# Sparse attention in two walks over the heads by token range, with the last block's selection beside the first walk and its weights normalised by GpSimd

## The chip, the cores and the metric

The kernel runs on one core of one Trainium2 chip. The metric is the device time of one execution in microseconds (us). Five engines run their own instruction streams and meet at semaphores: PE (TensorE, matmuls and transposes; PEld is its weight load), DVE (VectorE), ACT (ScalarE), POOL (GpSimd) and SP (SyncE, which issues the weight transfers here).

## The reference

A two-part network over 512 tokens of 1024 channels, all in float32: a block with stick-breaking attention and a state-space branch, then two layers with an RWKV time mix, a sparse attention, and convolutional feed-forward parts. The change touches the sparse attention alone. Cut to what matters:

```python
def dsa_attention(x, ...):
    # c_q, c_kv, k_idx, w_idx: low-rank projections of x, normalised
    def block(args):                      # 4 blocks of 128 queries
        s_idx = einsum('bthd,bsd->bths', qi_b, k_idx)
        score = einsum('bths,bth->bts', relu(s_idx), wi_b)
        score = where(causal, score, -inf)
        _, sel = top_k(score, 128)        # of up to 512 keys
        q_abs = einsum('bthd,hdc->bthc', q_b, w_uk)
        logits = einsum('bthc,btkc->bhtk', q_abs, kv_sel) * qk_scale
        logits = logits + bias_of_distance[head]
        p = softmax(where(dist >= 0, logits, -inf))
        o_lat = einsum('bhtk,btkc->bthc', p, kv_sel)
        return einsum('bthc,hcv->bthv', o_lat, w_uv)
```

There are 16 heads of 64 channels and a latent of 128 channels. The 128 best keys of a query are kept by a mask: unselected keys get -1e30 added to their logits.

## The kernel before

The kernel is one program of stages. Each stage is a block with one hand-written instruction stream per engine; a stage begins when all engines have ended the one before it. SP prefetches weights into a ring of six slots throughout. Two stages matter here.

**The selection stage** (lines 2531 to 2738) projects the inputs, makes index scores per query block b into `left(b)` and picks the top keys. Block 0 needs no selection. For blocks 1, 2 and 3, with 256, 384 and 512 keys, VectorE runs 16 rounds (line 2696 on). A round is three MAX8 (line 2700), each giving the eight largest scores of every query, and three MATCH_REPLACE8 (line 2703), which overwrite these with the marker TAKEN; each also issues a MATCH_VALUE_LOAD. Then line 2708 turns the marks into `mask` for each block, and line 2709 the causal mask of block 0. PE, ScalarE and GpSimd make the latent keys and the absorbed queries meanwhile.

**The attention stage** (lines 2754 to 2872) walks over the 16 heads hh. In it, per head:

- GpSimd adds the distance bias and the mask of all four blocks into `biased[hh % 2]` (line 2835), 128x128, 128x384, 128x256 and 128x512 in the order `TURN_OF`; from head 2 on it first waits until the masks of head hh - 2 are done.
- PE makes four logits matmuls, one per query block (line 2763), into banks 2, 3 and 4; it waits until VectorE has read the logits of head hh - 1.
- VectorE adds logits and bias and takes the row maximum (line 2816, four instructions with a read of the accumulator each, "masks" below), negates the maxima (line 2820), waits for the exponentials of the same head, inverts their sums (line 2822) and scales the four blocks (line 2826).
- ScalarE makes the exponentials with their sums (line 2844).
- PE transposes the ten 128x128 squares (line 2772) into banks 5 to 7, ScalarE copies them out in one instruction of 1280 columns (line 2858), PE makes the latent output in bank 1 (line 2780), ScalarE copies it (line 2867), and for each pair of heads PE makes the values (line 2790), which ScalarE gathers (line 2849).

The engines run ahead of each other: PE issues logits(hh + 2), turn(hh), values of an earlier pair and latent(hh - 1) in this order, ScalarE the copy of the transposes of hh, the gather, the exponentials of hh + 2 and the copy of the latent of hh - 1. `lg` has three buffers, `biased`, `pt_` and `olat` have two. The stage behind the attention is the output projection `d_wo`.

VectorE's waits of one head, which set its order, are these:

```python
dve.wait_ge(lg_masked, 4 * hh + 4)      # then negate
dve.wait_ge(exped, 4 * hh + 4)          # then reciprocal
dve.wait_ge(inverted, hh + 1)           # then four scales
```

Of the kernel before, what the change touches and what calls it, by code (L numbers as in the profile page):

```python
# [107 lines left out]
def program(nc, A, out, stop=None, dump=None):  # L108
# [23 lines left out]
    with ctx:  # L132
# [2381 lines left out]
        w_idx, best = small[:, 144:176], small[:, 176:208]  # L2514
# [16 lines left out]
        with nc.Block() as block:  # L2531
# [122 lines left out]
            def _(dve):  # L2654
# [41 lines left out]
                for k in range(TOPK // 8):  # L2696
                    for b in range(1, NB):
                        if k:
                            dve.wait_ge(select, 6 * k - 3 + b)
                        nc.vector.max(out=best[:, 8 * b:8 * b + 8], in_=left(b)[:, 0:(b + 1) * P]).then_inc(select, 1)  # L2700
                    for b in range(1, NB):
                        dve.wait_ge(select, 6 * k + b)
                        nc.vector.match_replace(out=left(b)[:, 0:(b + 1) * P], in_to_replace=best[:, 8 * b:8 * b + 8],
                                                in_values=left(b)[:, 0:(b + 1) * P], imm_value=TAKEN).then_inc(select, 1)
                dve.wait_ge(select, 6 * (TOPK // 8))
                for b in range(1, NB):
# [19 lines left out]
            def _(sp):  # L2726
# [6 lines left out]
                for i in range(2):  # L2733
# [6 lines left out]
        LG_BANK = [(2, 0), (3, 0), (2, P), (4, 0)]  # L2740
        L_AT = [0, P, 3 * P, 6 * P]
        TURN_OF = [0, 2, 1, 3]
# [8 lines left out]
                 "turned_moved", "olat_made", "olat_moved", "o_made", "o_moved"]  # L2751
        (bias_made, lg_made, lg_masked, negated, exped, inverted, scaled, pt_made, pt_moved, ol_made, ol_moved,
         oo_made, oo_moved) = (sem("dsa_" + n) for n in names)
        with nc.Block() as block:
            @block.tensor
            def _(pe):
                def logits(hh):
                    if hh:
                        pe.wait_ge(lg_masked, 4 * hh)
                    for b in TURN_OF:  # L2760
                        n = (b + 1) * P
                        bank, at0 = LG_BANK[b]
                        nc.tensor.matmul(PS[:, bank, at0:at0 + n], qabs[hh][:, b * P:(b + 1) * P], ckv_rev[:, T - n:T], start=True, stop=True).then_inc(lg_made, 1)  # L2763

                def turn(hh):
                    pe.wait_ge(scaled, 4 * hh + 4)
                    if hh:
                        pe.wait_ge(pt_moved, hh)
                    for i in range(NB):
                        for b in range(i, NB):  # L2770
                            at0 = SB_AT[i] + (b - i) * P
                            mm = nc.tensor.transpose(PS[:, 5 + at0 // T, at0 % T:at0 % T + P], lg[hh % 3][:, L_AT[b] + (b - i) * P:L_AT[b] + (b - i + 1) * P], mat("ident"))
                    mm.then_inc(pt_made, 1)

                def latent(hh):
                    pe.wait_ge(pt_moved, hh + 1)
                    if hh:
                        pe.wait_ge(ol_moved, hh)
                    for i in range(NB):
                        mm = nc.tensor.matmul(PS[:, 1, i * P:T], ckv_tok[:, i * P:(i + 1) * P], pt_[hh % 2][:, SB_AT[i]:SB_AT[i] + SB_W[i]],  # L2780
                                              start=i == 0, stop=i == NB - 1)
                    mm.then_inc(ol_made, 1)

                def values(pair):
# [3 lines left out]
                    for j in range(2):  # L2788
                        hh = 2 * pair + j
                        nc.tensor.matmul(PS[j * HD:(j + 1) * HD, 0, :], uv[:, hh * HD:(hh + 1) * HD], olat[j], start=True, stop=True, skip_group_check=True).then_inc(oo_made, 1)  # L2790
# [3 lines left out]
                for hh in range(H + 1):  # L2794
                    if hh + 2 < H:
                        logits(hh + 2)
                    if hh < H:
                        turn(hh)
                    if hh >= 3 and hh % 2:
                        values((hh - 3) // 2)  # L2800
                    if hh:
                        latent(hh - 1)
                values(H // 2 - 1)

            @block.vector
            def _(dve):
                for hh in range(H):
                    p = hh % 3
                    if hh >= 3:
# [161 lines left out]
```

## Time and profile before

| | |
|---|---|
| median of 3 runs | 2182.88 us (2181.28 to 2186.12) |
| profiled execution | 2182.14 us |
| its span | 2180.3 us, 31787 instructions |
| PE busy | 2031.5 us (93%) |
| VectorE busy | 1272.3 us (58%) |
| ScalarE busy | 819.9 us (38%) |
| GpSimd busy | 252.6 us (12%) |
| selection, from 1564.9 us to the stage's end | about 48.7 us |
| attention stage, 1613.8 to 1727.8 us | 114.0 us |

The busy shares are means over the whole span; the two stages of the change are some 7% of it and have limits of their own, so they are read by stretch. In the rows below a line of a timeline gives start, duration, engine, source line, operation and tiles; "x4" says that four neighbours of one line are merged, and the shape is that of the first. "idle before" is the engine's idle time, with what ended it. PEclk, the granted clock, is a share of full speed: 1.00 is 2.4 GHz and 0.50 is 1.2 GHz. A matmul's recorded duration includes its way through the array, so neighbours overlap.

### The profile page before, as it was taken

What the parts mean: (1) busy time and instruction counts of PE and PEld (TensorE: products, weight loads), DVE (VectorE), ACT (ScalarE), POOL (GpSimd) and SP (SyncE); (2) the same over time, 40 slices, a digit from 0 to 9 for tenths busy, and PEclk for the clock granted to TensorE, in tenths of its full rate; (3) what the DMA queues carried; (4) which work ended last, traced back from release to release, by engine and by line L of the source; (5) the groups of instructions that cost most, each with busy time, mean ns of one, the idle gap of its engine ahead of it and who ended that gap; (6) DMA issues with size and microseconds to landing.
All of it is one profiled execution on the core that took longest, in us unless ns stands there. A gap on an engine that the chain in (4) does not pass through costs nothing. (4 is left out here: it accounts for less than half of the span.)

```text
span 2180.3 us, 31787 instructions
## 1 busy us (share of the span) xinstructions
PE 2031.5 (93%) x13414; PEld 1559.8 (72%) x13414; DVE 1272.3 (58%) x1876; ACT 819.9 (38%) x1215; POOL 252.6 (12%) x175
## 2 busy tenths in 40 slices
PE   7999999999989997898899999999939899999998
PEld 3877767887767853787578888885516577888886
DVE  2335756665545477674577666434676367666535
ACT  3454654444333354323242222322426543222323
POOL 0000003324420003212400000000035100000000
PEclk9999999999999998999999999999969999999999
DMA  7323002211223310000212222223200022222221
GB/s 288 97 87 108 1 1 78 85 51 59 87 77 93 97 61 2 4 4 20 66 61 97 97 97 97 97 97 111 85 1 1 11 68 97 97 97 97 90 97 46
DMA packets 47023, 158.36 MB, mean 73 GB/s; under 512 B 5329, under 2 KB 7505, under 8 KB 46881
## 3 DMA queue, kind: packets, MB, share of 16 engines
q1 hardware_dynamic: 45296, 151.84, 21.3%
q10 hardware_dynamic: 1584, 4.49, 0.7%
q8 instruction: 106, 1.74, 0.3%
q14 instruction: 37, 0.30, 0.0%
HBM read 154.17 MB, written 2.14 MB: 72 GB/s over the span
## 5 line engine op out<-in xcount | busy, mean ns | idle before, releaser
L1043 PE MATMUL banks<-up_x_high,up_w_high 128*128 128x512 f32 x1056 | 411.7, 390 | 6.6 <-DVE up_w_low L1037 3.9
L1045 PE MATMUL banks<-up_x_high,up_w_low 128*128 128x512 f32 x1056 | 411.2, 389 | 0.0
L1044 PE MATMUL banks<-up_x_low,up_w_high 128*128 128x512 f32 x1056 | 411.2, 389 | 0.0
L1037 DVE TENSOR_TENSOR up_w_low<-weight_ring,up_w_high 128x1024 fp32r<-128x1024 f32 x132 | 161.6, 1225 | 268.7 <-ACT up_w_high L1032 268.7
L1032 ACT CAST up_w_high<-weight_ring 128x1024 fp32r<-128x1024 f32 x132 | 138.3, 1049 | 362.6 <-PE banks L1045 338.3
L1043 PEld LDWEIGHTS banks<-up_x_high,up_w_high 128*128 128x128 f32 x1056 | 198.2, 188 | 51.2 <-issue 9.5
L1045 PEld LDWEIGHTS banks<-up_x_high,up_w_low 128*128 128x128 f32 x1056 | 198.3, 188 | 41.3
L1044 PEld LDWEIGHTS banks<-up_x_low,up_w_high 128*128 128x128 f32 x1056 | 198.3, 188 | 40.8
L1579 POOL TENSOR_TENSOR hproj_w_low<-weight_ring,hproj_w_high 128x1024 fp32r<-128x1024 f32 x43 | 105.5, 2454 | 495.5 <-ACT hproj_w_high L1379 495.5
L1098 DVE SCALAR_TENSOR_TENSOR act<-banks,cols,act 128x511 f32<-128x511 f32 (+1 forms) x176 | 131.8, 749 | 6.2
L1254 PE MATMUL banks<-hproj_x_high,hproj_w_high 128*128 128x512 f32 x224 | 90.0, 402 | 5.2 <-DVE hproj_x_low L1530 3.4
L425 PE MATMUL banks<-rkv_x_high,rkv_w_high 128*128 128x512 f32 x192 | 76.2, 397 | 13.7 <-DVE rkv_x_low L496 13.5
L1140 ACT ACTIVATE act<-act 128x512 f32<-128x512 f32 x44 | 27.8, 632 | 160.7 <-DVE act L1098 160.7
L1256 PE MATMUL banks<-hproj_x_high,hproj_w_low 128*128 128x512 f32 x224 | 88.1, 393 | 0.0
L1255 PE MATMUL banks<-hproj_x_low,hproj_w_high 128*128 128x512 f32 x224 | 88.0, 393 | 0.0
L1379 ACT CAST hproj_w_high<-weight_ring 128x1024 fp32r<-128x1024 f32 x44 | 46.0, 1047 | 94.9 <-PE banks L1362 56.1
L449 DVE TENSOR_TENSOR qkv_w_low<-weight_ring,qkv_w_high 128x1024 fp32r<-128x1024 f32 x24 | 29.4, 1225 | 88.0 <-ACT qkv_w_high L445 88.0
L426 PE MATMUL banks<-rkv_x_low,rkv_w_high 128*128 128x512 f32 x192 | 75.7, 394 | 0.0
L427 PE MATMUL banks<-rkv_x_high,rkv_w_low 128*128 128x512 f32 x192 | 75.7, 394 | 0.0
L1095 DVE TENSOR_SCALAR act<-banks,cols 128x512 f32<-128x512 f32 x88 | 70.8, 804 | 0.0
L449 DVE TENSOR_TENSOR rkv_w_low<-weight_ring,rkv_w_high 128x1024 fp32r<-128x1024 f32 x24 | 29.3, 1225 | 62.2 <-ACT rkv_w_high L445 62.2
L2763 PE MATMUL banks<-stat,act 128*128 128x128 f32 (+3 forms) x96 | 33.2, 495 | 33.9 <-PEq L2531 26.8
(475 smaller groups left out, 3998.1 us busy)
## 6 DMA issues: line engine op xcount, KB each, us to landing
weight_ring<-in_up SPq DMA_DIRECT2D x88, 512.0 KB, 3.3
weight_ring<-in_down SPq DMA_DIRECT2D x44, 512.0 KB, 3.3
weight_ring<-in_w_ada SPq DMA_DIRECT2D x24, 512.0 KB, 5.7
weight_ring<-in_w_rkv SPq DMA_DIRECT2D x24, 512.0 KB, 3.6
weight_ring<-in_w_in SPq DMA_DIRECT2D x20, 512.0 KB, 3.7
weight_ring<-in_w_out SPq DMA_DIRECT2D x16, 512.0 KB, 3.5
weight_ring<-in_w_q SPq DMA_DIRECT2D x8, 512.0 KB, 4.6
weight_ring<-in_w_k SPq DMA_DIRECT2D x8, 512.0 KB, 3.6
```

The lines of the kernel that those rows point to most:

```text
L425: nc.tensor.matmul(PS[:, n, :], high, x_high[:, parts[s] % slots, :], start=k == 0, stop=False)
L426: nc.tensor.matmul(PS[:, n, :], high, x_low[:, parts[s] % slots, :], start=False, stop=False)
L1032: nc.scalar.copy(w_high[:, n % 2, :], ring[:, i % RING, :]).then_inc(wh_made, 1)
L1037: nc.vector.tensor_tensor(w_low[:, n % 2, :], ring[:, i % RING, :], w_high[:, n % 2, :].bitcast(f32), ALU.subtract).then_inc(wl_made, 1)
L1043: nc.tensor.matmul(PS[:, bank, :], high, x_high[:, k, :], start=start, stop=False)
L1044: nc.tensor.matmul(PS[:, bank, :], high, x_low[:, k, :], start=False, stop=False)
L1045: return nc.tensor.matmul(PS[:, bank, :], low, x_high[:, k, :], start=False, stop=stop)
L1098: nc.vector.scalar_tensor_tensor(out=dst(n)[:, j:], in0=PS[:, n % 4, 0:T - j], scalar=w_col(n, taps - 1 - j), in1=dst(n)[:, j:], op0=ALU.m ...
L1254: nc.tensor.matmul(PS[:, bank, :], high, x_high[:, k, :], start=k == 0, stop=False)
L1255: nc.tensor.matmul(PS[:, bank, :], high, x_low[:, k, :], start=False, stop=False)
L1256: return nc.tensor.matmul(PS[:, bank, :], low, x_high[:, k, :], start=False, stop=k == 7)
L1579: nc.gpsimd.tensor_tensor(w_low[:, t % 2, :], ring[:, (first + 1 + t) % RING, :], w_high[:, t % 2, :].bitcast(f32), ALU.subtract).then_inc ...
```

## The change

1. **Selection.** The 16 rounds of the selection stage cover blocks 1 and 2 only (`LAST` is 3, the last block), and their masks with block 0's.
2. **Two walks.** The attention stage takes 32 steps s in place of 16 heads. Steps 0 to 15 treat blocks 0, 1 and 2 of head s, steps 16 to 31 block 3 of head s - 16. Every product is cut to the tokens of its walk: logits of 128, 384 and 256 columns (768) in the first and 512 in the second; six transposes in the first and four in the second; latent and values over 384 and then 128 tokens. The logits alternate between two sets of banks, so PE waits for the masks of step s - 2 instead of the step before. In the second walk the transposes alternate between banks 5 and 6.
3. **The last block's rounds.** VectorE runs one MAX8 and MATCH_REPLACE8 round of 512 columns in each of steps 0 to 11 and two in steps 12 and 13, and makes the last block's mask in step 14. GpSimd waits for it before the bias of step 16.
4. **Normalisation.** In the first walk VectorE takes the reciprocals one step later, after masks and negation of step s + 1, and GpSimd multiplies the three blocks with them (`tensor_scalar` with a column of `rs`), before it adds the bias of step s + 2. In the second walk VectorE scales, as before.
5. Three more semaphores; a column range `best_last` beside `best`.

Its core:

```diff
-                    for b in range(1, NB):
+                    for b in range(1, LAST):
                         nc.vector.max(out=best[:, 8 * b:8 * b + 8], in_=left(b)[:, 0:(b + 1) * P]).then_inc(select, 1)
...
+        BLOCKS = lambda s: (0, 2, 1) if s < H else (LAST,)
+        done = lambda s: LAST * min(s, H) + max(s - H, 0)
+        tokens = lambda s: slice(0, LAST * P) if s < H else slice(LAST * P, T)
+        ROUNDS = [1] * 12 + [2] * 2
+        STEPS = 2 * H
...
 # PE
-                    if hh:
-                        pe.wait_ge(lg_masked, 4 * hh)
+                    if s >= 2:
+                        pe.wait_ge(lg_masked, done(s - 1))
...
 # VectorE, after the masks of step s
+                    nc.vector.tensor_scalar(nmx[:, cols], mx[:, cols], -1.0, None, ALU.mult).then_inc(negated, 1)
+                    if 0 < s <= H:
+                        invert(s - 1)
+                    if s < len(ROUNDS):
+                        for r in range(sum(ROUNDS[:s]), sum(ROUNDS[:s + 1])):
+                            best_of_last(r)
+                            take_last(r)
+                    if s == len(ROUNDS):
+                        nc.vector.tensor_scalar(mask[:, LAST, :][:, ::-1], left(LAST), TAKEN / 2, NEG, ALU.is_ge, ALU.mult).then_inc(last_mask, 1)
+                    if s < H:
+                        continue
+                    invert(s)
+                    for b in BLOCKS(s):
+                        nc.vector.tensor_scalar(part, part, rs[:, 4 * p + b:4 * p + b + 1], None, ALU.mult).then_inc(last_scaled, 1)
...
 # GpSimd
+                bias(0)
+                bias(1)
+                for s in range(STEPS):
+                    if s < H:
+                        pool.wait_ge(inverted, s + 1)
+                    for b in range(LAST if s < H else 0):
+                        nc.gpsimd.tensor_scalar(part, part, rs[:, 4 * p + b:4 * p + b + 1], None, ALU.mult).then_inc(scaled, 1)
+                    if s + 2 < STEPS:
+                        bias(s + 2)
```

where `best_of_last` is one MAX8 and `take_last` one MATCH_REPLACE8 over the 512 columns of `left(LAST)`, each waiting for the one before it, `invert` waits for the exponentials of its step and takes the reciprocals, and `bias(s)` waits for the masks of step s - 2 and adds the blocks of its walk. PE's and ScalarE's orders stay the same with s in the place of hh.

## Rows read from the trace of the kernel before

**Rows 1.** Busy time by stretch, with the granted clock; the first line names the columns.

```profile
...
core 0: us, PE busy (x) PEld busy (x) DVE busy (x) ACT busy (x) POOL busy (x), PEclk, DMA share, GB/s
1588.00:1613.50 25.50, 0.00 (x0) 0.00 (x0) 25.43 (x79) 0.68 (x2) 0.00 (x0) 0.56 0.00 0
1650.00:1704.80 54.80, 54.80 (x252) 35.42 (x253) 32.97 (x127) 37.56 (x96) 29.90 (x36) 1.00 0.00 1
```

**Rows 2.** Timeline of VectorE in the selection: start us, us, engine, line, operation.

```profile
1608.69 0.09 DVE L2703 MATCH_VALUE_LOAD act<-small,act 128x8 f32 x1
...
1609.35 1.48 DVE L2700 MAX8 small<-act 128x8 f32<-128x256 f32 x3
1610.73 0.08 DVE L2703 MATCH_VALUE_LOAD act<-small,act 128x8 f32 x1
```

**Rows 3.** Timeline where the selection ends and the attention begins.

```profile
1612.43 0.90 DVE L2708 TENSOR_SCALAR act<-act 128x256 f32<-128x256 f32 x3
...
1613.76 1.28 ACT L2844 ACT_TABLE_LOAD   x1 [25.08 <-PEq L2531]
```

**Rows 4.** Waits in the attention: us in total, times, longest.

```profile
DVE small L2822 <- ACT act L2844: 38.8, 16, 3.5
```

**Rows 5.** Timeline of VectorE and GpSimd, one head in the attention's middle.

```profile
1655.88 0.28 DVE L2816 CUSTOM_DVE_ANT_0 act<-banks,late 128x128 f32<-128x128 f32 x1
...
1656.56 0.42 DVE L2816 CUSTOM_DVE_ANT_0 act<-banks,late 128x256 f32<-128x256 f32 x1
...
1657.63 0.17 DVE L2820 TENSOR_SCALAR small<-small 128x4 f32<-128x4 f32 x1
...
1657.68 3.32 POOL L2835 TENSOR_TENSOR late<-ffn_act,act 128x128 f32<-128x128 f32 x4 [2.79 <-DVE small L2816]
...
1660.16 0.18 DVE L2822 RECIPROCAL small<-small 128x4 f32<-128x4 f32 x1 [2.36 <-ACT act L2844]
1660.38 1.70 DVE L2826 TENSOR_SCALAR act<-act,small 128x128 f32<-128x128 f32 x4
...
1662.00 0.28 DVE L2816 CUSTOM_DVE_ANT_0 act<-banks,aux 128x128 f32<-128x128 f32 x1
```

**Rows 6.** Timeline of PE over the same head and the next.

```profile
1657.65 2.43 PE L2763 MATMUL banks<-stat,act 128*128 128x128 f32 x8
1659.92 1.25 PE L2772 MATMUL banks<-squares,act 128*128 128x128 f32 x10
...
1662.11 2.42 PE L2780 MATMUL banks<-aux 128*128 128x512 f32 x8
```

**Rows 7.** GpSimd's groups by shape (busy us, mean ns).

```profile
L2417 POOL TENSOR_SCALAR w_out_act<-w_out_act,cols 128x512 f32<-128x512 f32 x8 | 13.5, 1702 | 4.5 <-POOLq L1912 4.5
...
L2835 POOL TENSOR_TENSOR late<-ffn_act,act 128x384 f32<-128x384 f32 x8 | 8.0, 995 | 0.0
...
L2835 POOL TENSOR_TENSOR late<-ffn_act,act 128x256 f32<-128x256 f32 x8 | 5.8, 724 | 0.0
...
L1847 POOL TENSOR_SCALAR late<-squares,cols 128x128 f32<-128x128 f32 x8 | 4.8, 623 | 187.4 <-PE banks L1738 187.4
...
L2835 POOL TENSOR_TENSOR late<-ffn_act,act 128x128 f32<-128x128 f32 x8 | 3.6, 453 | 47.0 <-SPq L2754 30.2 <-DVE small L2816 16.7
...
L2718 POOL TENSOR_SCALAR ffn_act<-ffn_act 128x512 f32<-128x512 f32 x1 | 0.6, 618 | 0.1
```

**Rows 8.** Timeline where VectorE's negation meets GpSimd's bias.

```profile
1617.05 3.31 POOL L2835 TENSOR_TENSOR aux<-ffn_act,act 128x128 f32<-128x128 f32 x4
...
1619.28 1.10 DVE L2820 TENSOR_SCALAR small<-small 128x4 f32<-128x4 f32 x1
```

**Rows 9.** ScalarE's 512-wide exponentials, group by shape.

```profile
L2844 ACT ACTIVATE act<-act,small 128x512 f32<-128x512 f32 x16 | 11.3, 707 | 0.0
```

**Rows 10.** Busy time of a stretch with gaps on PE; columns as in rows 1.

```profile
942.50:949.30 6.80, 4.42 (x164) 3.89 (x167) 6.39 (x10) 3.09 (x4) 2.37 (x1) 1.00 0.01 2
```

**Rows 11.** Timeline: the attention's last instruction.

```profile
1727.18 0.58 ACT L2849 COPY ffn_act<-banks 128x512 f32<-128x512 f32 x1 [1.21 <-PE banks L2790]
```

More of the change, by code:

```diff
@@ L2765, in turn @@
[L2765 to L2772, printed above, removed]
-                    mm.then_inc(pt_made, 1)
@@ L2775, in latent @@
[L2775 to L2781, printed above, removed]
+                        bank, at0 = logits_at(s, b)
+                        nc.tensor.matmul(PS[:, bank, at0:at0 + n], qabs[s % H][:, b * P:(b + 1) * P], ckv_rev[:, T - n:T], start=True, stop=True).then_inc(lg_made, 1)
@@ new lines, in turn @@
+                def turn(s):
+                    if s < H:
+                        pe.wait_ge(scaled, done(s + 1))
+                    else:
+                        pe.wait_ge(last_scaled, s - H + 1)
+                    if s:
+                        pe.wait_ge(pt_moved, s if s < H else max(H, s - 1))
+                    bank = 5 if s < H else 5 + s % 2
+                    for i in range(LAST if s < H else NB):
+                        for b in sorted(BLOCKS(s)):
+                            if b >= i:
+                                at0 = turned(s, i, b)
+                                mm = nc.tensor.transpose(PS[:, bank + at0 // T, at0 % T:at0 % T + P], lg[s % 3][:, L_AT[b] + (b - i) * P:L_AT[b] + (b - i + 1) * P], mat("ident"))
+                    mm.then_inc(pt_made, 1)
@@ new lines, in latent @@
+                def latent(s):
+                    pe.wait_ge(pt_moved, s + 1)
+                    if s:
+                        pe.wait_ge(ol_moved, s)
+                    last_key = LAST - 1 if s < H else LAST
+                    for i in range(last_key + 1):
+                        first = max(i * P, first_col(s))
+                        at0 = turned(s, i, first // P)
+                        n = tokens(s).stop - first
+                        mm = nc.tensor.matmul(PS[:, 1, first:first + n], ckv_tok[:, i * P:(i + 1) * P], pt_[s % 2][:, at0:at0 + n],
+                                              start=i == 0, stop=i == last_key)
@@ L2792, in _ @@
                 logits(0)
                 logits(1)
[L2794 to L2803, printed above, removed]
+                for s in range(STEPS + 1):
+                    if s + 2 < STEPS:
+                        logits(s + 2)
+                    if s < STEPS:
+                        turn(s)
+                    if s >= 3 and s % 2:
+                        values((s - 3) // 2)
+                    if s:
+                        latent(s - 1)
@@ L2805, in _, with best_of_last @@
+                values(STEPS // 2 - 1)
             @block.vector
             def _(dve):
-                for hh in range(H):
-                    p = hh % 3
-                    if hh >= 3:
-                        dve.wait_ge(pt_made, hh - 2)
-                    for i, b in enumerate(TURN_OF):
+                def best_of_last(r):
+                    if r:
+                        dve.wait_ge(last_selected, 2 * r)
+                    nc.vector.max(out=best_last, in_=left(LAST)).then_inc(last_selected, 1)
```

130 lines of the change are left out of this document (77 added, 53 removed).

## The prediction

> **What bounds the kernel now.** I read the busy time by stretch first, then the waits of the attention stretch, then one head of it on each engine. Two stretches belong to the change. From 1588 to 1613.5 us only VectorE works: 25.43 of 25.50 us, with PE at nothing and the granted clock down at 0.56, a mix of its two levels, 2.4 and 1.2 GHz [rows 1]. That is the end of the top-k selection, rounds of three MAX8 and three MATCH_REPLACE8 [rows 2]; nothing can start before its last mask at about 1613.5 [rows 3]. It stands on the path with its whole length. The attention follows, 1613.76 to 1727.76, 114.0 us [rows 3, 11]. In its middle PE counts as busy all the time [rows 1], but VectorE runs a closed loop just as long: the mask of one head begins at 1655.88 and that of the next at 1662.00, 6.12 us per head, of which 2.36 us wait for the exponentials of the same head [rows 4, 5]. PE's own work of a head is nearly the same: values to latent begin at 1662.11, logits run 2.43, transposes 1.25, latent 2.42, and with half a pair of value products that is some 6.1 us [rows 6]. Both loops bind; taking work from one alone would give nothing.
>
> **Selection.** 16 MAX8 and 16 MATCH_REPLACE8 with their loads, 512 wide, leave it. The last MATCH_REPLACE8 with its load goes from 1608.69 to 1609.35, 0.66 us. The three MAX8 begin at 1609.35 and last 1.48, the 512-wide one in them 0.68 by the pattern of its sister, and the next load starts at 1610.73, so it takes 0.58 of the issue time [rows 2]. 16 x 1.24 = 19.8 us, and the last block's mask (the largest of three that take 0.90 together) some 0.35 [rows 3]. The two-block rounds still alternate, so each waits for nothing that is not done. PE, ScalarE and GpSimd have ended by about 1588.7 (ScalarE sat idle 25.08 us before 1613.76 [rows 3]), and the new end is near 1593.5, so the whole 20.2 us comes off. Bounds: 19.5 and 20.6.
>
> **What the last block's rounds cost beside the first walk.** One round on its own is a MAX8 of 0.68 that must end, then load and replacement, some 1.46 us. VectorE has in each step of the first walk only three masks (1.1), a negation (0.17), a reciprocal (0.18) and that round: about 3.0 us, or 4.5 in the two steps with two rounds. Since the step below comes out at 5.8 us, I cost this at nothing; GpSimd's step is its cover, and without it each of 16 rounds would cost 1.46.
>
> **First walk, sixteen steps of blocks 0, 1 and 2.** PE has 768 columns instead of 1280 in logits and in latent, six transposes for ten, values over 384 tokens: 0.6 of 2.43 + 1.25 + 2.42 plus 0.4, about 4.0 us with the restarts [rows 6]. ScalarE has three exponentials and shorter copies, about 3.0. GpSimd now has two batches. The bias additions are the ones of before, 0.454 + 0.995 + 0.724 less the overlap of neighbours, 2.1 us [rows 7]. The normalisation is three tensor-by-column products of 128, 256 and 384 columns. No row has just these widths. Nearest is the same form at 128 columns, 623 ns mean over eight (L1847), and the same form with an addition at 512, 1702 ns (L2417); the form with two constants takes 618 ns for 512 (L2718) [rows 7]. What a column operand in the place of a constant does is plain from L1847: 128 columns cost what 512 do with constants. The means hold one disturbed case each, so I take about 0.6, 0.9 and 1.2 us, 2.7 together. Bounds: 1.1 by the constant form, 3.0 by the raw means.
>
> The Trainium skill, page "GPSIMD Engine Reference", section "Engine selection", says that GpSimd runs single-input elementwise work at about line rate. L2718 agrees, L1847 and L2417 do not [rows 7]; by the page the step would be that of the first rival, by the rows it is the one summed here.
>
> Now the order. GpSimd waits for the reciprocals of head s, multiplies, then adds the bias of head s+2. VectorE takes the reciprocals of s+1 only after the masks and the negation of head s+2, and the last of these masks needs the last of that bias. So multiplication, bias, mask, negation and reciprocal form one closed loop per step, whatever the rest does: 2.7 + 2.1 on GpSimd, then the 256-wide mask 0.42, negation 0.17, reciprocal 0.18 [rows 5], and three hand-overs, one with a double wait, 0.25 (GpSimd starts its bias 0.05 behind the beginning of the negation that follows the same masks [rows 5]). 5.8 us per step, bounds 4.2 and 6.2. Behind GpSimd's wait are queued the products and the bias of two heads on; PE's transposes wait for the products, but logits(s+3) come about 3.7 us behind them, with 2.5 us to spare. The exponentials are done long before their reciprocal is asked for.
>
> **Second walk, sixteen steps of block 3.** VectorE: mask of 512 columns 0.69 (0.28 and 0.42 for 128 and 256, [rows 5]), negation 0.17, exponential and its sum 0.80 (707 ns and the accumulator [rows 9]), reciprocal 0.18, scale 0.45, hand-overs 0.2: 2.5. GpSimd's 1.27 us bias starts at the mask's end and is gone when the scale wants to run. PE: 512 columns of logits, four transposes, 512 columns of latent, 128 of values, each with a restart: 0.4 of [rows 6] plus 0.2, 2.55. I take 2.55 per step; bounds 2.4, and 3.1 if ScalarE's copy of one latent, which stands behind an exponential, holds PE up every time.
>
> **The sum** from the start of the attention. Bias of heads 0 and 1 until 4.2; the negation of head 0 then waits for GpSimd as it did before, where 0.17 became 1.10 [rows 8]; mask of head 1 by 7.0; products and bias for head 2 by 12.3, its mask by 12.8. PE starts cold in both kernels. Thirteen steps of 5.8: 75.4. Then the hand-over: products of head 14, bias, mask, products of head 15 (2.7 us ahead of a bias that only needs 1.27), bias, mask, and one negation that waits for GpSimd: 13.6 to the mask of step 18. Thirteen steps of 2.55: 33.2. Behind the last mask: exponential to scale 1.8, then transposes, copy, latent, copy, values, copy with no copy over 0.58 [rows 11], 3.5. Together 12.8 + 75.4 + 13.6 + 33.2 + 5.3 = 140.3 us against 114.0: 26.3 more. The profiled execution is 2182.14 us (its span 2180.3), the median of the runs 2182.88; 2182.14 + 26.3 - 20.2 = 2188.2 us. What follows the attention is the same work with weights already loaded.
>
> **The rivals.** *GpSimd multiplies as fast as with constants (not slower, faster).* The three products cost 1.15 and the closed loop 4.25; it decides below about 2.3 us for the three, where the sum crosses the time of before. Sixteen batches on the path times 1.55 is 24.8 less: 2163.4. For it: L2718. Against: sixteen instructions with a column. Chance 0.13.
> *The gain and the loss cancel.* Start, hand-over or tail shorter by 4 us in all than I put them, or the widths between cost less: 2184. Chance 0.10.
> *The second walk runs at the ScalarE chain.* Mask, exponential, copy, latent, logits in one ring: 3.1 per step, fourteen times 0.55, 7.7 more: 2196. For it: the latent has one PSUM bank, so PE waits for each copy out of it. Against: the copies shrink to a quarter. Chance 0.13.
> *PE falls cold in the first walk.* It would work 4.0 of 5.8 us. A stretch before with 4.42 of 6.80 us busy kept the full clock [rows 10]. At half clock its step is some 7.5 and the walk 27 us longer: 2215; a few such stretches cost about 5. Chance 0.08.
> *The change doesn't hide the selection.* MAX8 and the products on GpSimd hold each other up, 16 x 1.46: 2211. Against: all 48 MAX8 and replacements, some of them beside GpSimd's work, keep one length. Chance 0.04.
> The forecast itself has 0.52, its own range is 2183 to 2194 (thirteen to sixteen steps times 0.3, and 2 for start and tail).
>
> **How the numbers follow.** 2188.2 is the time of the likeliest case. 2178 to 2199 takes in the cancelling case and the slow second walk; it leaves out the fast products and most of the cold and unhidden cases, about 0.2. A measurement of this kernel can tell about 0.2% from no change, which is 2178.5 to 2187.3. Of the forecast's 0.52 some 0.20 lies below 2187.3 and 0.32 above; with 0.13, 0.08 and 0.04 that is slower 0.57. Same: 0.20 and 0.07 of the cancelling case. Faster: 0.13 and 0.03.
>
> **What would show it.** In the changed profile the attention's first instruction stands near 1593.5. GpSimd is busy about 4.8 of each 5.8 us in the first walk, with products of 0.6, 0.9 and 1.2 us, and VectorE's largest wait is for its bias. PE has gaps of about 2 us per step at full clock. The second walk has steps of 2.5 to 2.6. The prediction is wrong if the products of one step take under 2.3 us together, if the steps of the first walk are not GpSimd's two batches plus about 1.0, or if the second walk's step is over 2.8.

## The result and the profile after

| | before | after |
|---|---|---|
| median, 18 runs each | 2183.09 us (2172.58 to 2186.9) | 2190.64 us (2182.11 to 2194.68) |
| ratio | | 1.0031, 95% interval 1.0018 to 1.0043 |
| span of the profiled execution | 2180.3 us | 2189.0 us |
| GpSimd busy | 252.6 us | 296.7 us |
| first MAX8 to the attention's start | 48.8 us | 28.4 us |
| attention stage | 114.0 us | 138.9 us |
| from its end to the end of the span | 452.6 us | 455.1 us |

The changed kernel is 0.3% slower. Forecast were 2188.2 us and "slower" as the likeliest sign.

The end of the selection and the start of the attention, timeline of the changed kernel (start, duration, engine, line, operation, tiles; the bracket is the idle time before, with its releaser):

```profile
1594.07 0.56 DVE L2709 TENSOR_SCALAR act<-act 128x256 f32<-128x256 f32 x2
1594.55 0.22 DVE L2710 COPY act<-squares 128x128 f32<-128x128 f32 x1
1595.06 1.28 ACT L2910 ACT_TABLE_LOAD   x1 [4.67 <-PEq L2532]
```

The first MAX8 stands at 1566.64, 1.7 us later than before, which lies in front of any changed line. From there to 1595.06 it is 28.42 us; before it was 48.82 (1564.94 to 1613.76). ScalarE's idle time ahead of the attention fell from 25.08 us [rows 3] to 4.67. So 20.4 us are gone.

One step of the first walk, the same timeline, VectorE, GpSimd and PE only:

```profile
1641.14 0.17 DVE L2862 TENSOR_SCALAR small<-small 128x3 f32<-128x3 f32 x1
1641.21 0.17 DVE L2842 RECIPROCAL small<-small 128x3 f32<-128x3 f32 x1
1641.30 0.67 DVE L2835 MAX8 small<-act 128x8 f32<-128x512 f32 x1
...
1641.48 2.73 POOL L2899 TENSOR_SCALAR act<-act,small 128x128 f32<-128x128 f32 x3 [0.85 <-DVE small L2842]
...
1642.07 0.68 DVE L2846 MATCH_REPLACE8 act<-small,act 128x512 f32<-128x512 f32 x1
...
1644.17 2.11 POOL L2889 TENSOR_TENSOR aux<-ffn_act,act 128x128 f32<-128x128 f32 x3
...
1644.26 0.88 PE L2792 MATMUL banks<-squares,act 128*128 128x128 f32 x6 [1.95 <-POOL act L2899]
...
1646.32 0.42 DVE L2857 CUSTOM_DVE_ANT_0 act<-banks,aux 128x256 f32<-128x256 f32 x1
...
1646.78 0.17 DVE L2862 TENSOR_SCALAR small<-small 128x3 f32<-128x3 f32 x1
```

Read it as a ring. The reciprocal (1641.21) frees the products on GpSimd (2.73 us), behind them on the same engine comes the bias (2.11 us), the last mask of VectorE follows it (1646.32), the negation stands at 1646.78, and the next reciprocal right behind it. One turn is 5.64 us. The round of the last block (1641.30 to 1642.75) fits into VectorE's wait. PE waited 1.95 us for the products. The waits of the stage say the same; columns are waiter, releaser, total us, times, longest:

```profile
PE banks L2792 <- POOL act L2899: 25.7, 13, 3.5
...
DVE act L2857 <- POOL late L2889: 20.7, 14, 4.2
POOL act L2899 <- DVE small L2842: 15.9, 16, 2.8
```

VectorE's old largest wait, 38.8 us for the exponentials [rows 4], has been replaced by waits for GpSimd's bias. And GpSimd's products by width (busy us, mean ns | idle before):

```profile
L2899 POOL TENSOR_SCALAR act<-act,small 128x384 f32<-128x384 f32 x16 | 19.9, 1246 | 0.0
L2899 POOL TENSOR_SCALAR act<-act,small 128x256 f32<-128x256 f32 x16 | 14.9, 933 | 0.0
...
L2899 POOL TENSOR_SCALAR act<-act,small 128x128 f32<-128x128 f32 x16 | 9.8, 610 | 15.9 <-DVE small L2842 15.9
```

### The profile page after: what moved, and what is told of

Its sections match the earlier page's. It is cut to its first block and busy times, and to the rows that moved or that the text cites. A ratio compares the mean times of both kernels' runs of the same rounds, so it can differ in the third digit from the quotient of the medians.

```text
span 2189.0 us, 32188 instructions
## 1 busy us (share of the span) xinstructions
PE 2042.9 (93%) x13542; PEld 1573.0 (72%) x13542; DVE 1265.0 (58%) x1860; ACT 826.4 (38%) x1255; POOL 296.7 (14%) x223
## 3 DMA queue, kind: packets, MB, share of 16 engines
q10 hardware_dynamic: 1584, 4.49, 0.7%
## 5 line engine op out<-in xcount | busy, mean ns | idle before, releaser
L1037 DVE TENSOR_TENSOR up_w_low<-weight_ring,up_w_high 128x1024 fp32r<-128x1024 f32 x132 | 161.6, 1225 | 271.6 <-ACT up_w_high L1032 271.6
L425 PE MATMUL banks<-rkv_x_high,rkv_w_high 128*128 128x512 f32 x192 | 75.7, 394 | 13.6 <-DVE rkv_x_low L496 13.5
L426 PE MATMUL banks<-rkv_x_low,rkv_w_high 128*128 128x512 f32 x192 | 75.4, 393 | 0.0
```

The source lines that it names most:

```text
L425: nc.tensor.matmul(PS[:, n, :], high, x_high[:, parts[s] % slots, :], start=k == 0, stop=False)
L426: nc.tensor.matmul(PS[:, n, :], high, x_low[:, parts[s] % slots, :], start=False, stop=False)
L1037: nc.vector.tensor_tensor(w_low[:, n % 2, :], ring[:, i % RING, :], w_high[:, n % 2, :].bitcast(f32), ALU.subtract).then_inc(wl_made, 1)
```

## The experiments

Each kernel changes the changed kernel, except where it says otherwise, and ran beside the kernel before on the same chip; ratios are to that one. "Stage" is the attention from its first instruction to its last, in the profiled execution; "step" is the distance from one negation to the next in the first walk, and where the steps differ (e5, e10) the mean from step 2 to step 14. The experiments ran on three chips, on which the kernel before had medians of 2180.4, 2181.9 and 2184.6 us, so the ratios are what to compare. All of them together:

| kernel | median us (runs) | ratio, 95% interval | stage us | step us |
|---|---|---|---|---|
| before | 2183.09 (18) | 1 | 114.0 | 6.12 (whole head) |
| changed | 2190.64 (18) | 1.0031 [1.0018, 1.0043] | 138.9 | 5.64 |
| e1: constant, one operation (no division) | 2182.7 (12) | 1.0024 [1.0003, 1.0046] | 136.5 | 5.38 |
| e3: all selection before | 2215.09 (6) | 1.016 [1.013, 1.0191] | 139.5 | 5.63 |
| e5: bias first | 2176.25 (12) | 0.9981 [0.9962, 1.0] | 126.2 | 4.94 |
| e4: VectorE, same step | 2166.78 (12) | 0.9936 [0.9915, 0.9957] | 115.5 | 3.97 |
| e6: column, two operations | 2167.72 (6) | 0.9934 [0.9909, 0.996] | 117.3 | 4.30 |
| e7: constants, two operations (no division) | 2164.63 (4) | 0.9919 [0.9889, 0.9949] | 113.5 | 4.04 |
| e9: e4 with all selection before | 2181.63 (12) | 1.0003 [0.9986, 1.002] | 113.5 | 3.97 |
| e2: VectorE, one step late | 2169.84 (8) | 0.9943 [0.9921, 0.9965] | 117.0 | 3.88 to 5.45 |
| e10: e6 and e5 together | 2162.67 (6) | 0.9899 [0.9877, 0.9921] | 108.7 | 3.83 |
| changed, beside e10 | 2191.8 (8) | 1.0026 [1.0005, 1.0047] | 140.4 | 5.64 |

The theory at this point was that of the prediction: GpSimd's two batches close a ring, the products are slow because of their column operand, and the rounds are hidden. The first four kernels ask which part costs what.

**e1, a constant in the place of the column.**

```diff
-nc.gpsimd.tensor_scalar(part, part, rs[:, 4 * p + b:4 * p + b + 1], None, ALU.mult)
+nc.gpsimd.tensor_scalar(part, part, 1.0, None, ALU.mult)
```

> The changed kernel, but in the first walk GpSimd multiplies by the constant 1.0 in place of the column of reciprocals; the division by the sums is left out there. Everything else, the waits too, is unchanged. Theory (GpSimd's products, bias, masks, negation and reciprocal are one closed loop of 5.64 us per step, and a column operand makes the products dear): the three products take about 1.2 us together in place of 2.73, the step becomes about 4.1 us, the attention stage some 24 us shorter than its 138.9, about 2167 us in all. Rival (the step is held by PE, which works 4 us and falls cold in the gaps, or by VectorE with the rounds): the products shorten but the step stays above 5.3 us and the time within 5 us of 2190.6.

GpSimd's groups of this kernel:

```profile
L2899 POOL TENSOR_SCALAR act<-act 128x384 f32<-128x384 f32 x16 | 18.9, 1179 | 0.0
L2899 POOL TENSOR_SCALAR act<-act 128x256 f32<-128x256 f32 x16 | 13.6, 850 | 0.0
...
L2899 POOL TENSOR_SCALAR act<-act 128x128 f32<-128x128 f32 x16 | 8.6, 535 | 15.7 <-DVE small L2842 15.7
```

The three cost 2.56 us with a constant and 2.79 with the column. The column is worth 0.07 to 0.08 us an instruction. The step shrank by 0.26 and the stage by 2.4 (its hand-over between the walks came out 1.1 us longer, 14.47 for 13.35, for which see the last run), so the ring is real, but the cause that I gave for the price of the products is wrong, and the rival's "as fast as with constants" doesn't hold for a constant in this form either.

**e3, the last block's rounds back in the selection stage** (the walks and GpSimd's products stay).

```diff
-for b in range(1, LAST):     # selection rounds and masks
+for b in range(1, NB):
...
-if s < len(ROUNDS):          # attention, after the reciprocals
-    for r in range(sum(ROUNDS[:s]), sum(ROUNDS[:s + 1])):
-        best_of_last(r)
-        take_last(r)
```

> The changed kernel with the last block's 16 rounds and its mask put back into the selection stage; two walks and GpSimd's products stay. Theory (the rounds are hidden beside the first walk and cost nothing there): the selection stage is 20.4 us longer, the step of the first walk stays 5.64 us, the attention stage keeps its 138.9 us, in all about 2211 us. Rival (the rounds delay VectorE's masks): the step of the first walk falls by up to 1.4 us where one round stood, and the time is below 2205 us.

The step stayed at 5.63 us, in steps 12 and 13 too. The selection took 48.8 us again. So under GpSimd's ring the rounds cost nothing, the double ones neither. They do cost 0.8 us ahead of the ring: from the negation of step 0 to that of step 1 it is 3.08 us with a round and 2.29 without. The stage, 139.5 against 138.9, hides this, because its hand-over between the walks took 14.9 us for 13.35; against the second profile of the changed kernel, whose hand-over was as long (140.4, the last run), it is 1.0 us shorter. The whole kernel is 1.6% slower than before: this is the price of the rest of the change with no gain against it.

**e5, the bias first.** GpSimd adds the bias of step s + 2 before it waits for the reciprocals of step s.

```diff
 for s in range(STEPS):
+    if s + 2 < STEPS:
+        bias(s + 2)
     if s < H:
         pool.wait_ge(inverted, s + 1)
     ...                                  # the three products
-    if s + 2 < STEPS:
-        bias(s + 2)
```

> The changed kernel with GpSimd's order turned round: in each step the bias of step s+2 first, then the wait for the reciprocals and the products of step s. Same work on every engine. Theory (a closed loop through VectorE, of which some 0.85 us is hand-over and VectorE's masks, negation and reciprocal): the loop is cut, GpSimd works without a pause, the step becomes its bare load, 2.11 + 2.73 = 4.85 us, the stage about 12 us shorter, in all 2178 us. Rival (GpSimd's order does not matter, or VectorE's negation now waits for GpSimd's instruction each time and closes the loop again): 5.4 us or more per step, within 4 us of 2190.6.

The stage took 126.2 us, 12.7 less, with the same instructions of the same lengths. The negation of VectorE now falls beside a bias:

```profile
1640.12 1.43 DVE L2862 TENSOR_SCALAR small<-small 128x3 f32<-128x3 f32 x1
...
1641.73 2.72 POOL L2901 TENSOR_SCALAR act<-act,small 128x128 f32<-128x128 f32 x3 [0.20 <-DVE small L2842]
```

A three-column negation that costs 0.17 us alone took 1.43: it ended when the running bias did, as in [rows 8]. That eats a part of what the shorter ring gives, and the steps are irregular, 3.9 and 5.8.

**e4, the normalisation back on VectorE in the same step,** with the round between negation and reciprocal; GpSimd has the bias alone.

```diff
 # VectorE, step s: masks, negation, round, then
+    invert(s)
+    dve.wait_ge(inverted, s + 1)
+    for b in sorted(BLOCKS(s)):
+        part = lg[p][:, L_AT[b]:L_AT[b] + (b + 1) * P]
+        nc.vector.tensor_scalar(part, part, rs[:, 4 * p + b:4 * p + b + 1], None, ALU.mult)
```

> Two walks with the last block's rounds in the first, but the normalisation back on VectorE: per step masks, negation, the round, then reciprocals and scales of the same step, so that the round runs while the exponentials do. GpSimd only adds the bias. Theory: VectorE's step is masks 1.15, negation 0.2, exponentials 1.65 with the round of 1.46 inside them, reciprocal 0.2, scales 0.95 plus a short wait for GpSimd, 4.25 us; PE needs 4.0. Sixteen steps are 21 us shorter than in the changed kernel, in all about 2169 us, 14 below the kernel before. Rival (the walk in two by itself costs too much, or PE at half clock sets the pace): over 5 us per step and not below 2180.

VectorE's timeline of one step:

```profile
1612.48 0.17 DVE L2862 TENSOR_SCALAR small<-small 128x3 f32<-128x3 f32 x1
1612.56 0.69 DVE L2835 MAX8 small<-act 128x8 f32<-128x512 f32 x1
...
1613.36 0.68 DVE L2846 MATCH_REPLACE8 act<-small,act 128x512 f32<-128x512 f32 x1
1614.30 0.17 DVE L2842 RECIPROCAL small<-small 128x3 f32<-128x3 f32 x1 [0.27 <-ACT act L2900]
1614.51 0.88 DVE L2874 TENSOR_SCALAR act<-act,small 128x128 f32<-128x128 f32 x3
...
1616.45 0.17 DVE L2862 TENSOR_SCALAR small<-small 128x3 f32<-128x3 f32 x1
```

3.97 us a step, and the stage is back at 115.5. The round lies in the time in which VectorE would wait for the exponentials anyway: only 0.27 us of that wait is left. The three scales cost VectorE 0.88 us, less than a third of GpSimd's 2.73. So the last block's selection can be hidden for nearly nothing; the move of the normalisation to GpSimd is what costs 23.4 us of the stage.

After e1 the price of a product was open. What L1847, L2417 and the products have in common, and L2718 has not, is that they carry one operation; L2718 carries two. The next kernel asks that.

**e6, the column again, with a second operation that adds zero.**

```diff
-nc.gpsimd.tensor_scalar(part, part, rs[:, 4 * p + b:4 * p + b + 1], None, ALU.mult)
+nc.gpsimd.tensor_scalar(part, part, rs[:, 4 * p + b:4 * p + b + 1], 0.0, ALU.mult, ALU.add)
```

> The changed kernel with a second operation on GpSimd's products, multiply by the column and add the constant 0.0; the result is the same. With the constant 1.0 in place of the column the products had taken 2.48 us for three, so the column was not what makes them dear; the one fast row of the kernel before (618 ns for 512 columns) differs also in that it has two operations. Theory A (an instruction with one operation is the slow one): products 1.2 us together, step 4.1 us, attention stage some 24 us shorter than 138.9, about 2166 us. Rival B (the column and the lone operation are both slow, only two constants are fast): products 2.7 us, step 5.6, 2190 us.

GpSimd's groups, and one batch in the timeline:

```profile
L2899 POOL TENSOR_SCALAR act<-act,small 128x384 f32<-128x384 f32 x16 | 9.4, 585 | 0.0
L2899 POOL TENSOR_SCALAR act<-act,small 128x256 f32<-128x256 f32 x16 | 7.6, 478 | 0.0
...
L2899 POOL TENSOR_SCALAR act<-act,small 128x128 f32<-128x128 f32 x16 | 6.0, 377 | 15.8 <-DVE small L2842 15.8
```

```profile
1637.34 1.39 POOL L2899 TENSOR_SCALAR act<-act,small 128x128 f32<-128x128 f32 x3 [0.85 <-DVE small L2842]
```

More arithmetic, half the time: a batch is 1.39 us where it was 2.73. The ring shrank by the same 1.34 (5.64 to 4.30), sixteen times which is 21.4; the stage went from 138.9 to 117.3, 21.6. The kernel is 0.7% faster than the one before, and it computes the whole of the reference.

**e7, two constants and two operations.**

```diff
-nc.gpsimd.tensor_scalar(part, part, rs[:, 4 * p + b:4 * p + b + 1], None, ALU.mult)
+nc.gpsimd.tensor_scalar(part, part, 1.0, 0.0, ALU.mult, ALU.add)
```

> The changed kernel with GpSimd's products as multiply by 1.0 and add 0.0, two constants; the division by the sums is left out in the first walk. Both A and B of the run before expect fast products here, 1.2 us for the three, step 4.1 us, attention stage about 114 us. A third theory C (the fast row was fast for its place, not for its form) expects 2.5 us for the three and a step of 5.4.

```profile
L2899 POOL TENSOR_SCALAR act<-act 128x384 f32<-128x384 f32 x16 | 8.2, 511 | 0.0
L2899 POOL TENSOR_SCALAR act<-act 128x256 f32<-128x256 f32 x16 | 6.5, 405 | 0.0
...
L2899 POOL TENSOR_SCALAR act<-act 128x128 f32<-128x128 f32 x16 | 4.9, 303 | 16.0 <-DVE small L2842 16.0
```

The four forms stand as a square now, sum of the means at 128, 256 and 384 columns:

| | one operation | two operations |
|---|---|---|
| column | 2.79 us | 1.44 us |
| constants | 2.56 us | 1.22 us |

The number of operations is worth 1.35 us, the column 0.22. That the fast row L2718 was fast for its place and not for its form is excluded: these products stand in the place of the dear ones. Per column of the tile it is (1179 - 535) / 256 = 2.5 ns with one operation and (511 - 303) / 256 = 0.8 ns with two. The Trainium skill, page "GPSIMD Engine Reference", section "Engine selection", has single-input work run at about line rate; the runs agree for the form with two operations, 0.8 ns per column, and not for the form with one, which is the one this kernel uses: its 2.5 ns are more than the 2.1 ns of GpSimd's two-input bias addition ((995 - 453) / 256 [rows 7]).

**e9, e4 with the whole selection before the attention:** the two walks alone.

```diff
-for b in range(1, LAST):     # selection rounds and masks, on e4
+for b in range(1, NB):
...                           # and no rounds in the attention
```

> The two walks alone: selection of all blocks in its own stage as in the kernel before, normalisation on VectorE in the same step. Theory (splitting the walk costs about what the stages of e4 say, and the rounds there were hidden under the exponentials): the step stays 3.97 us, the attention stage is 115 us or 1 to 2 less where e4 had its two double rounds, against 114.0 before; in all within 3 us of the kernel before. Rival (the rounds did cost VectorE time beside the walk): the step falls below 3.7 us and the kernel is over 4 us faster than before.

VectorE in one step of it:

```profile
1659.19 0.17 DVE L2862 TENSOR_SCALAR small<-small 128x3 f32<-128x3 f32 x1
1661.01 0.18 DVE L2842 RECIPROCAL small<-small 128x3 f32<-128x3 f32 x1 [1.65 <-ACT act L2891]
```

The stage takes 113.5 us, the step 3.97: the walk by token range is worth 0.6 us in itself, and the ratio, 1.0003, can't be told from no change. The step is the same as in e4, with 1.65 us of waiting for the exponentials where e4 has a round and 0.27. That is the cover of the round, seen with and without. Only the two double rounds of e4 stick out (5.13 us in steps 12 and 13), and they are the 2.1 us between the two stages.

**e2, VectorE scales one step late,** after the round of the next step.

```diff
+    if 0 < s <= H:           # VectorE, after the round of step s
+        dve.wait_ge(inverted, s)
+        for b in range(LAST):
+            q = (s - 1) % 3
+            part = lg[q][:, L_AT[b]:L_AT[b] + (b + 1) * P]
+            nc.vector.tensor_scalar(part, part, rs[:, 4 * q + b:4 * q + b + 1], None, ALU.mult)
```

> As the run with the normalisation on VectorE in the same step, but one step late as in the changed kernel: masks, negation, reciprocals of the step before, round, scales of the step before. VectorE no longer waits for exponentials, its load is 1.15 + 0.2 + 0.1 + 1.4 + 0.9 = 3.75 us, as much as PE's 3.75. Theory: step 3.8 us, attention stage about 113 us, 2 to 3 us less than the 115.5 of the same-step form. Rival (the scales now meet GpSimd's bias, which runs for 2.1 us behind the masks, and wait for it): 4.0 us per step or more, no gain.

```profile
1616.70 1.28 DVE L2877 TENSOR_SCALAR act<-act,small 128x128 f32<-128x128 f32 x3
...
1618.04 0.88 PE L2792 MATMUL banks<-squares,act 128*128 128x128 f32 x6 [0.51 <-DVE act L2877]
```

Here VectorE waits for no exponential, and still the stage takes 117.0, 1.5 more than e4 and not the 113 expected. The scales now fall beside GpSimd's bias and take 1.28 us for 0.88, PE waits for them, and the steps alternate between 3.88 and 4.36 with three longer ones. The ratios of e2 and e4 lie within each other's intervals, so this order is no worse and no better for the whole kernel.

**e10, two operations and the bias first.** The edits of e5 and e6 together.

```diff
 for s in range(STEPS):
+    if s + 2 < STEPS:
+        bias(s + 2)
     ...
-    nc.gpsimd.tensor_scalar(part, part, rs[...], None, ALU.mult)
+    nc.gpsimd.tensor_scalar(part, part, rs[...], 0.0, ALU.mult, ALU.add)
```

> The changed kernel with both mends: products as multiply by the column and add 0.0 (1.39 us for three in place of 2.73, as measured), and the bias of step s+2 ahead of the products of step s. The result is the same. Theory (the step is the largest of what is left: GpSimd's load 1.39 + 2.11 = 3.5 us, VectorE's 3.0 us plus the negation's wait for GpSimd, PE's 3.75 us at full clock): 3.8 us per step in place of 4.29, attention stage 109 to 111 us against 117.3, about 2160 us, 1% below the kernel before. Rival (with the loop already at 4.29 the order gains nothing, since the negation now waits up to 1.2 us for GpSimd's instruction): stage over 115 us, no faster than 2166.

3.83 us a step in the mean, the stage 108.7 us (8.6 less than e6, for the order alone), the median 2162.67: 1.0% faster than the kernel before and 1.3% faster than the changed one on the same chip, and the fastest version here that computes all of the reference. GpSimd waits 0.2 to 1.3 us for the reciprocals, and the steps are uneven (2.4 to 4.5 us), since the negation, 0.17 us alone, takes up to 1.61 beside a bias:

```profile
1640.79 1.39 POOL L2901 TENSOR_SCALAR act<-act,small 128x128 f32<-128x128 f32 x3 [0.20 <-DVE small L2842]
1642.14 2.11 POOL L2889 TENSOR_TENSOR aux<-ffn_act,act 128x128 f32<-128x128 f32 x3
1644.63 1.40 POOL L2901 TENSOR_SCALAR act<-act,small 128x128 f32<-128x128 f32 x3 [0.38 <-DVE small L2842]
```

**The changed kernel once more,** beside e10.

> The changed kernel itself beside the run before, on the same chip and at the same time, for its ratio and for how far the stretches outside the two stages scatter. Expected: first walk 5.64 us per step, attention stage 138.9 us and selection stage as measured; outside the two stages any difference to the kernel before is scatter of the execution, of either sign and up to 5 us. Rival (the change costs some 4 us outside its stages as well, as in its first profile): the rest is again 4 us longer than in the kernel before.

2191.8 us, ratio 1.0026, the step 5.64 again. Outside the two stages this profile is 7.6 us longer than that of the kernel before, 5.5 of them ahead of the first MAX8 and 2.1 behind the attention, so the rival of this run (again longer, not scatter of either sign) holds for what lies behind. The stage took 140.4 this time: the hand-over between the walks, from the negation of step 15 to that of step 18, was 14.85 us for 13.35, chiefly because the exponential of step 17 came late. In the first profile it follows its negation (1691.14) at once, in this one (negation at 1695.04) 1.4 us later:

```profile
1691.33 0.72 ACT L2910 ACTIVATE act<-act,small 128x512 f32<-128x512 f32 x1
```

```profile
1696.46 0.72 ACT L2910 ACTIVATE act<-act,small 128x512 f32<-128x512 f32 x1
```

ScalarE first has to copy the transposes and gather the values of an earlier pair, and here PE made both at half clock: the granted clock was 0.50 from 1692.9 to 1696.3, six transposes took 1.54 us for 0.88 and a value product 0.90 for 0.54. e1 and e3 have a stretch at 0.50 at the same place and the same late step (4.49 and 4.46 us from the negation of step 17 to the next; 4.38 here and 2.89 in the first profile, which has no such stretch).

## Why the prediction was right, and where not

The sum of the stage, term by term, against the trace:

| term | predicted us | measured us |
|---|---|---|
| selection, last block taken out | -20.2 (-19.5 to -20.6) | -20.4 |
| start to the masks and negation of step 2 | 12.8 | 12.3 |
| thirteen steps of the first walk | 75.4 (5.8 each) | 73.4 (5.64) |
| hand-over to step 18 | 13.6 | 13.3 |
| thirteen steps of the second walk | 33.2 (2.55) | 32.9 (2.53) |
| behind the last mask | 5.3 | 7.0 |
| attention stage | 140.3 | 138.9 |
| rest of the kernel | 0 | +4.2 |
| whole, against the profile of before | +6.1 | +8.7 |

That the total came so near is in part luck: inside the stage the first walk was put 2.0 us too long and the tail 1.7 too short, and 4.2 us fell outside the two stages, where the prediction had nothing.

**Selection: right.** The arithmetic on the rounds [rows 2] came within 0.2 us, and the whole of it was on the path.

**The ring of the first walk: right in its members.** Products and bias on GpSimd, mask, negation, reciprocal: 2.73 + 2.11 + the rest makes 5.64. e5 shows that it is the order that closes the ring, since turning the two batches round gives 12.7 us back with no instruction made shorter; e1, e6 and e7 show that the step moves with the products (batches shorter by 0.25, 1.34 and about 1.6 us, steps by 0.26, 1.34 and 1.60). The step was 0.16 too long in the sum, in the hand-overs, and 13 x 0.16 = 2.1 is, but for rounding, that row of the table.

**The price of the products: right in size, wrong in its reason.** The step that failed is "what a column operand in the place of a constant does is plain from L1847". L1847 (one operation, a column) and L2718 (two operations, constants) differ in two things, and I put all of the difference on the column [rows 7]. The square of e1, e6 and e7 shows 0.22 us a batch for the column and 1.35 for the missing second operation. The rows that I took, L1847 and L2417, happened to be of the right form in both respects, so 0.6, 0.9 and 1.2 us came out, and 610, 933 and 1246 ns were measured. That the size was right is therefore luck in the choice of the rows. The reason mattered all the same: by mine, nothing short of another engine would help; by the right one, half a line makes the change a gain of 0.7%.

**The rounds beside the first walk: right.** They cost nothing under the ring and 0.8 us in step 0, ahead of it (e3), and, which the prediction denied ("without it each of 16 rounds would cost 1.46"), they cost next to nothing without GpSimd's cover too: in e4 the wait for the exponentials covers them, 1.65 us in e9 against 0.27. There only the doubled rounds cost, 2.1 us together.

**The second walk: right.** After its first two the steps alternate between 2.36 and 2.58. With PE busy all the time, the copy of the latent holds nothing up, and the rival that had 3.1 a step is out. In the windows (us, then busy time of PE, PEld, DVE, ACT and POOL, the granted clock, DMA share, GB/s) of the changed kernel, a stretch at the first walk's start, one of its middle and one of the second walk:

```profile
1606.20:1616.50 10.30, 7.49 (x22) 5.00 (x21) 5.42 (x20) 4.66 (x15) 8.61 (x12) 0.50 0.01 2
1620.00:1650.00 30.00, 21.93 (x104) 13.83 (x104) 14.61 (x56) 15.92 (x46) 25.77 (x33) 0.94 0.00 1
1704.00:1724.00 20.00, 20.00 (x132) 14.43 (x131) 11.84 (x41) 13.08 (x36) 10.18 (x8) 1.00 0.00 1
```

**PE falling cold: it happened, for short stretches, and cost nothing in the walk.** From 1606.2 to 1616.5 the granted clock was 0.50, at 1633.5 and at 1667.7 it fell for 3.4 us each. The steps in these stretches are still 5.63 to 5.65 us. It is not that half clock costs little: in the first stretch the transposes, the latent and the logits of one step took 1.54, 2.77 and 2.51 us, and PE worked from 1610.45 to 1616.85 on them, 6.4 us and more than a step; at full clock they take 0.88, 1.46 and 1.47. But the stretches were short, and PE, which waits about 2 us in each step at full clock (1.95 in the step shown for the result), made them up. So the rival's walk at half clock from end to end, 2215 us, did not run and is not refuted; its "a few such stretches cost about 5" is what ran, at 0 in the walk. Where such a stretch met the hand-over, as in the second profile of the changed kernel, it cost 1.5 us.

**The tail: mis-sized.** 7.0 us for 5.3, of which mask to scale took the 1.8 foreseen (1726.9 to 1728.6). Behind the scale of the last step:

```profile
1729.17 0.60 PE L2792 MATMUL banks<-squares,act 128*128 128x128 f32 x4
...
1730.07 1.16 PE L2804 MATMUL banks<-aux 128*128 128x128 f32 x8
...
1731.67 1.13 PE L2804 MATMUL banks<-act,aux 128*128 128x128 f32 x8 [0.45 <-ACT aux L2934]
1732.84 0.27 ACT L2934 COPY ffn_act<-banks 128x128 f32<-128x128 f32 x1 [1.31 <-PE banks L2804]
...
1733.67 0.27 ACT L2915 COPY ffn_act<-banks 128x128 f32<-128x128 f32 x1 [0.56 <-PE banks L2814]
```

I drew the chain of one head: transposes, copy, latent, copy, values, copy. But PE issues the latent of step 30 behind the transposes of step 31, and both latents go through one bank, so the last one also waits for the copy of the one before it. A chain at the end of a pipeline contains what the pipeline still owes.

**What follows the attention: predicted at nothing, measured at +2.5.** From the attention's end to the end of the span it took 452.6 us before and 455.1 after, over the same instructions. Windows of the kernel before, from just behind its attention:

```profile
1730.90:1734.40 3.50, 3.31 (x8) 2.67 (x9) 1.78 (x3) 0.18 (x1) 0.00 (x0) 0.51 0.00 0
1734.40:1741.40 7.00, 7.00 (x33) 5.77 (x32) 1.61 (x2) 1.57 (x2) 0.00 (x0) 1.00 0.24 74
```

and of the changed one:

```profile
1735.90:1742.70 6.80, 5.44 (x13) 4.36 (x14) 2.95 (x4) 1.34 (x2) 0.00 (x0) 0.50 0.00 0
...
1814.40:1817.80 3.40, 3.40 (x10) 2.64 (x9) 1.63 (x3) 1.56 (x2) 0.00 (x0) 0.50 0.32 124
```

Both pause PE while the output projection's first operands are made. Before, the clock is down for 3.4 us (from 1730.9) and that is all; after, for 6.8 us, and once more for 3.4 us some eighty us later. That second dip begins 0.5 us behind a pause of PE of 1.94 us (1812.0 to 1813.96, a wait for VectorE's L1037); the same pause stands in every one of the twelve profiles, 77 to 78 us behind the attention's end, with the dip or without. By the beginning of that pause the changed kernel has lost 1.1 us, and the other 1.4 come behind it. Over the twelve profiles there are two groups: in before, e2, e4, e6, e7 and e9 the second dip is missing and the part behind the attention takes 452.4 to 453.2 us; in the two profiles of the changed kernel, e1, e3, e5 and e10 the second dip is there and it takes 454.6 to 455.2. e4, at 453.2, has the long first dip of 6.8 us without the second and is 0.7 us above the kernel before. The cost goes with the dips. What decides which group a kernel falls into is open: dear products don't (those of e10 are cheap), nor does the stage's length (108.7 us in e10, 117.3 in e6). The first dip was 6.8 us long in the seven profiles in which it began 1.1 to 2.0 us behind the attention's end, and 3.4 us in the five in which it began 3.0 to 3.7 us behind it.

The remaining 1.7 us lie ahead of the first MAX8, over unchanged instructions. That start stands anywhere from 1555.9 to 1570.5 in the twelve profiles, so a single profile can't tell it from nothing. With +24.9 - 20.4 + 2.5 = 7.0 the three stretches explain the 7.6 us between the medians within what these medians can tell. For the other kernels the same account comes less near: the stretches of e4 give -18.2 and its median -13.6 (its profile is also its fastest run), those of e3 +27.6 and its median +34.7. A stretch's length comes from one execution, so I hold the differences inside the stage, not the last microseconds of the whole.

**The share of each part,** from the stages: the two walks alone -0.6 us (e9); the last block's rounds taken along -20.4 in the selection and +2.1 for the double ones (e4); the normalisation on GpSimd +23.4 on top of e4, of which 21.6 is the one-operation form (e6); the dips of the clock behind the attention +2.5.

## What to carry to other kernels

Price an instruction from a row of exactly its form: engine, widths, operands and the number of operations; where two rows differ in two things, neither explains the other. When work moves to another engine, follow the ring that it closes with what already runs there, and put the piece that waits for nobody ahead of the piece that waits: that order alone was worth 12.7 us here, and 8.6 with the faster products. A short piece of independent work is free where the engine waits in every turn, so look at the wait, 1.65 us, before looking for an engine with a low share of busy time.

## What was not expected of the hardware

- GpSimd's `tensor_scalar` takes about half the time with two operations as with one: 377, 478 and 585 ns against 610, 933 and 1246 ns at 128, 256 and 384 columns. Why is not shown by any run. It holds for multiplication here and fits L2417, a lone addition of a column, which takes 1557 ns at 512 columns (median of eight): 610 + 384 x 2.5 = 1570.
- VectorE's negation of three columns took 1.43 us beside a bias of GpSimd and 0.17 alone, and three scales 1.28 beside and 0.88 alone; MAX8 and MATCH_REPLACE8 kept their lengths beside GpSimd's work (0.66 to 0.70 and 0.68 us), and so did the reciprocal (0.16 to 0.18 us), except behind a stretched negation in e5, where it took up to 0.33.
- The granted clock was 0.50 with PE counted busy for 7.49 of 10.30 us. Behind a pause of PE of 1.94 us that all twelve profiles share, it fell to 0.50 in six of them and stayed at 1.00 in the other six.
